# Four places of the second lap and eight of the last lap of each layer cross in 8 MB transfers

## The chip, the cores and the metric

The kernel runs on one core of a Trainium2 chip. The metric is the device time of one execution in microseconds (us), the median over runs. A core has TensorE (PE, matrix products), VectorE (DVE), ScalarE (ACT), GpSimd (POOL) and SyncE (SP), each with an instruction queue of its own; they wait for one another by semaphores. Here SyncE alone issues the transfers from HBM into on-chip memory, and 16 DMA engines carry them out.

## The reference

One sequence of 256 rows by 1024 columns, float32, goes through two layers. Layer 0 has stick-breaking attention, layer 1 sliding-window attention with sinks; each is followed by a hierarchical mixture of experts with 4 groups of 8 experts, of which every token takes two of one group. In the mixture every expert's weights are read:

```python
for g in range(N_GROUPS):
    h = jax.nn.silu(jnp.einsum('td,edf->tef', xt, w_gate[g])) * jnp.einsum('td,edf->tef', xt, w_up[g])
    y = y + jnp.einsum('tef,efd->td', h * combine[:, g, :, None], w_down[g])
```

Gate, up and down matrices of one expert are 1024x512, 1024x512 and 512x1024 numbers of 4 bytes, 6 MB together. With 32 experts in each of two layers that is 384 MB, nearly all of what the kernel reads.

## The kernel before, in words

The weights pass through `ring`, twelve slots of 2 MB (128 partitions by 4096 float32, 16 KB a partition). A layer's experts are taken in 8 laps of four experts. A lap has twelve places, one slot's filling each: places 3e and 3e+1 are the two halves of gate and up of expert e, and place 3e+2 its down matrix. So places 0 to 2 are expert 0, 3 to 5 expert 1, 6 to 8 expert 2, 9 to 11 expert 3. Each lap fills the whole ring once.

PE's program for a lap is `quad`. It gathers the tokens of four experts (`gather`, L1515), and for each expert multiplies by gate and up (`gate_up`, L1532, 32 matmuls a place), by down (L1596, 32 matmuls), and adds the result to the sums in the right rows (`combine`, L1502, one expert late: that of expert e-1 stands between gate/up and down of expert e). Every place is preceded by a wait for its weights: `wait_m` on the semaphore of its slot, `first_landed` for place 0, and `half_landed`, `most_landed` and the slot's own for the parts of place 11. L1562 makes rows for two experts' sums, and L1311 are matmuls that nothing reads and that only keep PE busy before the last expert's. The order of PE's program is written out by hand and the change leaves it alone.

When PE has read a place, POOL (`free_experts`) raises `freed` by one, place after place. SyncE's program fills the ring: it waits until `freed` tells that the slots of the coming places have been read, and issues the transfer. Who raises PE's semaphores depends on the lap:

- Laps 0, 1 and 7 (the first, second and last of a layer) cross in small transfers, by the table `LOADS`: one or two places each, of 2 or 4 MB, with place 0 cut in two and place 11 in three. The transfer raises the semaphore itself when it lands. Lap 1 (`load_second`) has places 0 to 3 cut more finely still. Lap 7 is `load_quad` (L655 to L679).
- Laps 2 to 6 (`LAPS_FEW`) cross in three transfers of 8 MB, four places each (`issue_many`, L572). Here SyncE is told of the landing, by `many_landed`, and raises the places' semaphores by hand (`tell`, L574 to L584). As a program that waits can't issue, `load_few` puts each wait behind the next issue: issue places 0 to 3, tell 8 to 11 of the lap before, issue 4 to 7, tell 0 to 3, issue 8 to 11, tell 4 to 7.

The host packs each lap's weights in the order of its transfers (`expert_slots`, by `loads_of`), so a partition's share of a transfer is one row: 16 KB for one place, 32 KB for two, 64 KB for four. Behind lap 7 SyncE loads the weights of the next attention (`load`, L542), which take slots that lap 7 leaves.

Of the kernel before, what the change touches and what calls it, by code (L numbers as in the profile page):

```python
# [45 lines left out]
RING = 12  # L46
SLOT = 4096
NQ = EXP // QUAD
SLOTS_QUAD = 3 * QUAD
# [41 lines left out]
MOE_AT = ((10, 11, 8, 9, 0, 1, 2, 3, 4, 5, 6, 7), (4, 5, 6, 7, 10, 11, 8, 9, 2, 3, 0, 1))  # L91

LOADS = [(0, 1), (1, 1), (2, 2), (4, 2), (6, 2), (8, 1), (9, 1), (10, 1), (11, 1)]

LAPS_FEW = range(2, NQ - 1)
LOADS_FEW = [(0, 4), (4, 4), (8, 4)]


LOADS_SECOND = [(0, 1), (1, 1), (2, 1), (3, 1)] + LOADS[3:]


def loads_of(lap):
    return LOADS_FEW if lap in LAPS_FEW else LOADS_SECOND if lap == 1 else LOADS


def score_half(m, a):
# [129 lines left out]
def build(nc, x, first_in_, small_in, w_a, w_moe0, w_b, w_moe1, final_norm, out):  # L236
    w_moe = (w_moe0, w_moe1)
    ctx = ExitStack()
    with ctx:
# [133 lines left out]
        gu_first = sem("gu_first")  # L373
# [96 lines left out]
        def slot(b):  # L470
            return ring[:, b, :]
# [61 lines left out]
        def _(sp_):  # L533
# [26 lines left out]
            def load_layer(layer, before):  # L560

                def source(g, s, n):

                    lap = w_moe[layer][bass.ds(g, 1)]
                    return lap[:, P * SLOT * s:P * SLOT * (s + n)].rearrange("a (p n) -> (a p) n", p=P)

                def issue_many(g, its, s, n):

                    src = source(g, s, n)
                    sp_.wait_ge(freed, its * SLOTS_QUAD + (layer * RING + s + n))  # L570
                    b = min(MOE_AT[layer][s:s + n])
                    sp_.dma_start(ring[:, b:b + n, :].rearrange("p b n -> p (b n)"), src  # L572
                                  ).then_inc(many_landed[layer][s // 4], 16)

                def tell(s, count):

                    sp_.wait_ge(many_landed[layer][s // 4], count)
                    for b in dict.fromkeys(SIGNAL[layer][s:s + 4]):
                        sp_.sem_inc(landed[b], 16)  # L579
                    if s == 0:  # L580
                        sp_.sem_inc(first_landed, 16)
                    if s + 4 == SLOTS_QUAD:
                        sp_.sem_inc(half_landed, 16)
                        sp_.sem_inc(most_landed, 16)  # L584

                def load_few(g, its, count, last_told):

                    issue_many(g, its, 0, 4)
                    if last_told is not None:
                        tell(8, last_told)  # L590
                    issue_many(g, its, 4, 4)
                    tell(0, count)
                    issue_many(g, its, 8, 4)
                    tell(4, count)

                def laps(r):

                    def at(g):
                        lit = sp_.snap(r * NQ + g)
                        return sp_.snap(lit + before)  # L600

                    seen = sp_.snap(r * (16 * len(LAPS_FEW)))
                    load_quad(0, at(0), False)
                    load_second(1, at(1), sp_.snap(r * 80 + 80), sp_.snap(r + 1))
                    first = LAPS_FEW[0]
                    load_few(first, at(first), seen + 16, None)
                    with nc.Fori(0, len(LAPS_FEW) - 1, engines=[sp_.engine]) as i:
                        g, count = sp_.snap(i + (first + 1)), sp_.snap(seen + i * 16)
                        load_few(g, at(g), count + 32, count + 16)
                    after = LAPS_FEW[-1] + 1  # L610
                    load_quad(after, at(after), True, sp_.snap(seen + 16 * len(LAPS_FEW)))
                    for g in range(after + 1, NQ):
                        load_quad(g, at(g), True)

                def load_second(g, its, second, copied):

                    half = SLOT // 2
                    place = [slot(MOE_AT[layer][s]) for s in range(4)]
                    src = [source(g, s, 1) for s in range(4)]
                    taken = its * SLOTS_QUAD + layer * RING  # L620
                    block = SLOT // 4
                    sp_.wait_ge(half_psum, T * (layer + 1))
                    sp_.dma_start(ahead, src[0][:, 0:block]).then_inc(ahead_in[layer], 16)
                    sp_.wait_ge(gu_first, its)
                    sp_.dma_start(place[0][:, block:half], src[0][:, block:half]).then_inc(second_in[layer], 16)
                    sp_.wait_ge(freed, taken + 1)
                    sp_.dma_start(place[0][:, half:], src[0][:, half:]).then_inc(landed[MOE_AT[layer][0]], 16)
                    sp_.wait_ge(gu_third, its)
                    sp_.dma_start(place[1][:, 0:half], src[1][:, 0:half]).then_inc(second_in[layer], 16)
                    sp_.wait_ge(freed, taken + 2)  # L630
                    sp_.dma_start(place[1][:, half:], src[1][:, half:]).then_inc(second_in[layer], 16)
                    for s in (2, 3):
                        sp_.wait_ge(freed, taken + (s + 1))
                        sp_.dma_start(place[s], src[s]).then_inc(second_in[layer], 16)
                    for s, n in LOADS_SECOND[4:]:
                        b = MOE_AT[layer][s]
                        sp_.wait_ge(freed, taken + (s + n))
                        if s == SLOTS_QUAD - 1:
                            last = source(g, s, n)
                            m, r = slice(half, 3 * SLOT // 4), slice(3 * SLOT // 4, SLOT)  # L640
                            sp_.dma_start(slot(b)[:, 0:half], last[:, 0:half]).then_inc(half_landed, 16)
                            sp_.dma_start(slot(b)[:, m], last[:, m]).then_inc(most_landed, 16)
                            sp_.dma_start(slot(b)[:, r], last[:, r]).then_inc(landed[b], 16)
                        else:
                            sp_.dma_start(ring[:, b:b + n, :].rearrange("p b n -> p (b n)"), source(g, s, n)
                                          ).then_inc(landed[b], 16)
                        if s == 4:

                            sp_.wait_ge(second_in[layer], second)
                            for told in (1, 2):  # L650
                                sp_.sem_inc(landed[MOE_AT[layer][told]], 16)
                            sp_.wait_ge(ahead_copied[layer], copied)
                            sp_.sem_inc(first_landed, 16)

                def load_quad(g, its, early, last_told=None):  # L655
                    for s, n in LOADS:
                        src = source(g, s, n)
                        b, r = MOE_AT[layer][s], slice(0, SLOT)
                        if s == 2 and last_told is not None:
                            tell(8, last_told)  # L660
                        if s == 0:

                            r = slice(SLOT // 2, SLOT)
                            if early:
                                sp_.wait_ge(gu_first, its)
                            else:
                                sp_.wait_ge(freed, its * SLOTS_QUAD + (layer * RING + 1))
                            sp_.dma_start(slot(b)[:, 0:SLOT // 2], src[:, 0:SLOT // 2]).then_inc(first_landed, 16)
                        sp_.wait_ge(freed, its * SLOTS_QUAD + (layer * RING + s + n))
                        if n == 2:  # L670
                            sp_.dma_start(ring[:, b:b + n, :].rearrange("p b n -> p (b n)"), src
                                          ).then_inc(landed[b], 16)
                            continue
                        if s == SLOTS_QUAD - 1:

                            m, r = slice(SLOT // 2, 3 * SLOT // 4), slice(3 * SLOT // 4, SLOT)
                            sp_.dma_start(slot(b)[:, 0:SLOT // 2], src[:, 0:SLOT // 2]).then_inc(half_landed, 16)
                            sp_.dma_start(slot(b)[:, m], src[:, m]).then_inc(most_landed, 16)
                        sp_.dma_start(slot(b)[:, r], src[:, r]).then_inc(landed[b], 16)  # L679

                return passes(sp_, layer, before, load_quad, None, laps)

# [1082 lines left out]
```

## Time and profile before

| | |
|---|---|
| median of 3 runs | 1083.83 us (1083.39 to 1084.42) |
| the profiled execution: its time | 1084.96 us |
| the profiled execution: its span, first to last instruction | 1082.1 us |
| mean granted TensorE clock | 0.909 of full speed |
| PE busy | 855.5 us (79%) |
| ACT, DVE, POOL busy | 212.4, 162.9, 16.3 us |
| moved by DMA | 433.85 MB, 401 GB/s over the span |

The profile is of one execution. Its span counts from the first to the last instruction of the program, and its time has some 2.9 us more around it. The granted clock is the share of full speed (2.4 GHz) that TensorE was allowed. In the 40 slices of the page each slice is 27 us, and a digit is a busy share in tenths.

### The profile page before, as it was taken

The page shows a single profiled execution, that of the slowest core. Times are in us where ns is not written, and L with a number is a line of the kernel's source. Part 1 is how long each engine was busy: PE and PEld are TensorE (multiplying, and loading weights), DVE is VectorE, ACT ScalarE, POOL GpSimd, SP SyncE. Part 2 cuts the span into 40 slices and gives each one's busy share as a digit, 9 for nine tenths or more (in the row PEclk, how much of TensorE's full clock was granted, in tenths as well). Part 3 has the DMA queues.
Part 4 walks back from the last instruction along what each step waited for, and adds up shares of the span by engine and source line. Part 5 has one row for each costly group of instructions (what it writes and reads, how often), then busy time and mean ns, then how long its engine had stood idle before and what let it go on. Part 6 is the DMA issues. An engine that isn't in the chain of part 4 may idle for free.

```text
span 1082.1 us, 23111 instructions
## 1 busy us (share of the span) xinstructions
PE 855.5 (79%) x10032; PEld 518.9 (48%) x10032; DVE 162.9 (15%) x510; ACT 212.4 (20%) x489; POOL 16.3 (2%) x39
## 2 busy tenths in 40 slices
PE   9999999965867766666879999996584857766686
PEld 4787465633534443434545546653252534433343
DVE  1334230100000000000113613110010000100001
ACT  1122131220211112020212513212020201111021
POOL 0000000000000000000001000000000000000000
PEclk9999999988888888887999999998797988888898
DMA  9981679999999999999999967999999999999997
GB/s 382 427 385 65 253 293 433 441 438 429 431 429 434 446 429 431 431 434 420 432 423 428 430 245 298 427 437 443 434 431 426 436 441 434 431 429 436 420 427 296
DMA packets 19465, 433.85 MB, mean 401 GB/s; under 512 B 2160, under 2 KB 2416, under 8 KB 6000
## 3 DMA queue, kind: packets, MB, share of 16 engines
q1 hardware_dynamic: 19440, 433.51, 94.1%
q8 instruction: 17, 0.28, 0.1%
q14 instruction: 8, 0.07, 0.0%
HBM read 432.45 MB, written 1.05 MB: 401 GB/s over the span
## 4 chain that ended last, share of the span: by engine, by line
DMA 63%; PE 33%; DVE 2%; issue 1%; ACT 0%; SPq 0%; DVEq 0%; ACTq 0%; POOLq 0%
DMA ring<-in_w_moe 63%; PE ps L1386 5%; PE ps L1370 5%; PE ps L1532 5%; PE ps L1596 3%; PE ps L1338 3%; PE ps L1620 3%; PE ps L1515 2%; PE ps L1502 1%; PE ps L1311 1%; PE ps L1562 1%; PE ps L1692 1%; PE ps L1435 1%; PE ps L1423 1%; PE ps L1318 1%
## 5 line engine op out<-in xcount | busy, mean ns | idle before, releaser
L1532 PE MATMUL ps<-ring,xT 128*32 128x256 f32 x4096 | 268.6, 407 | 99.5 <-SPq L579 61.6
L1532 PEld LDWEIGHTS ps<-ring,xT 128*32 128x32 f32 x4096 | 128.8, 116 | 207.1 <-SPq L579 66.4
L1596 PE MATMUL ps<-ring,hT 128*32 128x256 f32 x2048 | 141.2, 421 | 103.9 <-SPq L579 85.7
L1596 PEld LDWEIGHTS ps<-ring,hT 128*32 128x32 f32 x2048 | 66.6, 119 | 170.4 <-issue 114.4
L1173 DVE TENSOR_TENSOR sil<-sil,ps 128x128 f32<-128x128 f32 x64 | 18.4, 288 | 570.2 <-ACT sil L875 570.2
L1515 PE MATMUL ps<-oT,h 128*128 128x128 f32 x512 | 79.5, 294 | 1.1 <-DVE oT L1144 0.7
L1502 PE MATMUL ps<-oT 32*128 32x256 f32 x1024 | 73.3, 400 | 8.1 <-ACT oT L878 8.1
L878 ACT ACTIVATE oT<-ps 128x256 f32<-128x256 f32 x64 | 24.5, 383 | 278.5 <-PE ps L1596 278.5
L1515 PEld LDWEIGHTS ps<-oT,h 128*128 128x128 f32 x512 | 64.1, 193 | 27.0 <-issue 19.4
L875 ACT ACTIVATE sil<-ps 128x128 f32<-128x128 f32 x64 | 17.7, 277 | 287.4 <-PE ps L1532 287.4
L866 ACT ACTIVATE xT<-ps,par 128x128 f32<-128x128 f32 x128 | 47.0, 367 | 102.4 <-PE ps L1515 98.6
L1502 PEld LDWEIGHTS ps<-oT 32*128 32x128 f32 x1024 | 46.3, 184 | 37.8 <-issue 20.7
L1370 PE MATMUL ps<-ring,oT 128*128 128x512 f32 x128 | 56.9, 597 | 0.4 <-DVE oT L1247 0.4
L1386 PE MATMUL ps<-xT,ring 128*128 128x256 f32 x256 | 56.9, 381 | 0.0
L1386 PEld LDWEIGHTS ps<-xT,ring 128*128 128x128 f32 x256 | 48.2, 190 | 7.7 <-issue 1.5
L1311 PE MATMUL ps<-par 128*128 128x256 f32 x192 | 50.0, 397 | 0.0
L1135 DVE TENSOR_TENSOR oT<-par,rank 128x128 f32<-128x128 f32 x68 | 16.1, 277 | 177.1 <-PE ps L1515 177.1
L1311 PEld LDWEIGHTS ps<-par 128*128 128x128 f32 x192 | 33.9, 189 | 13.0 <-issue 9.8
L1370 PEld LDWEIGHTS ps<-ring,oT 128*128 128x128 f32 x128 | 23.7, 190 | 28.5 <-issue 28.5
L1562 PEld LDWEIGHTS ps<-par,oT 128*32 128x32 f32 x1024 | 33.1, 120 | 7.7 <-issue 4.0
L1562 PE MATMUL ps<-par,oT 128*32 128x128 f32 x1024 | 36.7, 286 | 0.0
L1338 PE MATMUL ps<-ring,oT 128*128 128x512 f32 x64 | 29.0, 612 | 0.2 <-DVE oT L983 0.2
(142 smaller groups left out, 460.2 us busy)
## 6 DMA issues: line engine op xcount, KB each, us to landing
ring<-in_w_moe SPq DMA_DIRECT2D x16, 4096.0 KB, 19.1
ring<-in_w_moe SPq DMA_DIRECT2D x26, 2048.0 KB, 24.8
ring<-in_w_moe SPq DMA_DIRECT2D x20, 1024.0 KB, 18.7
ring<-in_w_a SPq DMA_DIRECT2D x7, 2048.0 KB, 20.2
ring<-in_w_b SPq DMA_DIRECT2D x4, 2048.0 KB, 35.2
ring<-in_w_moe SPq DMA_DIRECT2D x14, 512.0 KB, 28.3
ring<-in_first SPq DMA_DIRECT2D x1, 1536.0 KB, 9.1
h<-in_x SPq DMA_DIRECT2D x2, 512.0 KB, 14.6
```

The lines of the kernel that those rows point to most:

```text
L866: nc.scalar.activation(xg[:, k, :], ps[:, B_XG[k % 2], 0:QUAD * CAP], ACT.Copy, scale=gain[:, gi, k:k + 1]).then_inc(xg_done, 1)
L878: nc.scalar.activation(yq, ps[:, B_Y, 0:D // 4], ACT.Copy).then_inc(y_act, 1)
L1311: MM(ps[:, bank, 2 * P:4 * P], ident, par[:, 0:2 * P], start=True, stop=True)
L1338: return MM(ps[:, 4 + 2 * half + t, :], xTa[:, k, P * t:P * (t + 1)], wv, start=k == 0, stop=k == KD - 1)
L1370: last = MM(ps[:, WO_BANKS[layer][i], :], oT[:, m, P * t:P * (t + 1)], w[:, m, :], start=m == 0, stop=m == KD - 1)
L1386: last = MM(ps[:, j, 0:SEQ], w[:, k, c0:c0 + P], xT[:, k, :], start=k == 0, stop=k == KD - 1)
L1502: last = MM(acc[:, t, c, :], selT[r, e % 2, t, :], yq[r, :], start=False, stop=False, skip_group_check=True)
L1515: last = MM(ps[:, B_XG[k % 2], 0:QUAD * CAP], h[:, t, P * k:P * (k + 1)], selg[:, t, :], start=t == 0, stop=t == T - 1)
L1532: last = MM(ps[CAP * j:CAP * (j + 1), B_GU, 0:2 * P].rearrange("p (u f) -> p u f", u=2), xg[:, kk, CAP * e:CAP * (e + 1)], w[:, k, :, P * ...
L1562: last = MM(ps[CAP * c:CAP * (c + 1), B_SEL, at:at + P], selg[:, t, CAP * (e0 + x):CAP * (e0 + x + 1)], ident, start=True, stop=True, skip ...
L1596: last = MM(ps[CAP * c:CAP * (c + 1), B_Y, 0:256], hT[:, b, CAP * j:CAP * (j + 1)], w[:, j, 256 * c:256 * (c + 1)], start=j == 0, stop=j = ...
L1620: last = MM(ps[:, 6 + i % 2, :], xT[:, k, P * t:P * (t + 1)], w[:, k, :], start=k == 0, stop=k == KD - 1)
```

## The change

Places 8 to 11 of lap 1 become one transfer of 8 MB (`issue_many`) in place of six; SyncE tells of them in `load_few` of lap 2, behind the issue of its places 0 to 3. `load_few` has no special first case any more, and its loop takes all five laps 2 to 6. Lap 7 gets a function of its own, `load_last`: places 0 to 3 and 4 to 7 cross in one transfer of 8 MB each instead of two (of place 0), one, one, one and one; places 8 to 11 cross as before, four places in six transfers, through `load_place`. `load_quad` serves lap 0 alone and does there what it did. The number of bytes is the same.

```diff
@@ -96,11 +96,12 @@
 LOADS_FEW = [(0, 4), (4, 4), (8, 4)]
 
 
-LOADS_SECOND = [(0, 1), (1, 1), (2, 1), (3, 1)] + LOADS[3:]
+LOADS_SECOND = [(0, 1), (1, 1), (2, 1), (3, 1), (4, 2), (6, 2), (8, 4)]
+LOADS_LAST = LOADS_FEW[:2] + LOADS[5:]
 
 
 def loads_of(lap):
-    return LOADS_FEW if lap in LAPS_FEW else LOADS_SECOND if lap == 1 else LOADS
+    return {0: LOADS, 1: LOADS_SECOND, NQ - 1: LOADS_LAST}.get(lap, LOADS_FEW)
 
 
 def score_half(m, a):
@@ -583,34 +584,51 @@
                         sp_.sem_inc(half_landed, 16)
                         sp_.sem_inc(most_landed, 16)
 
-                def load_few(g, its, count, last_told):
+                def load_few(g, its, count):
 
                     issue_many(g, its, 0, 4)
-                    if last_told is not None:
-                        tell(8, last_told)
+                    tell(8, count)
                     issue_many(g, its, 4, 4)
                     tell(0, count)
                     issue_many(g, its, 8, 4)
                     tell(4, count)
 
+                def load_last(g, its, count):
+
+                    issue_many(g, its, 0, 4)
+                    tell(8, count)
+                    issue_many(g, its, 4, 4)
+                    tell(0, count)
+                    for s, n in LOADS_LAST[2:]:
+                        sp_.wait_ge(freed, its * SLOTS_QUAD + (layer * RING + s + 1))
+                        load_place(g, s)
+                    tell(4, count)
+
+                def load_place(g, s):
+
+                    b, src, half = MOE_AT[layer][s], source(g, s, 1), SLOT // 2
+                    if s == SLOTS_QUAD - 1:
+                        m, r = slice(half, 3 * SLOT // 4), slice(3 * SLOT // 4, SLOT)
+                        sp_.dma_start(slot(b)[:, 0:half], src[:, 0:half]).then_inc(half_landed, 16)
+                        sp_.dma_start(slot(b)[:, m], src[:, m]).then_inc(most_landed, 16)
+                        sp_.dma_start(slot(b)[:, r], src[:, r]).then_inc(landed[b], 16)
+                    else:
+                        sp_.dma_start(slot(b), src).then_inc(landed[b], 16)
+
                 def laps(r):
 
                     def at(g):
                         lit = sp_.snap(r * NQ + g)
                         return sp_.snap(lit + before)
 
-                    seen = sp_.snap(r * (16 * len(LAPS_FEW)))
-                    load_quad(0, at(0), False)
+                    seen = sp_.snap(r * (16 * (len(LAPS_FEW) + 1)))
+                    load_quad(0, at(0))
                     load_second(1, at(1), sp_.snap(r * 80 + 80), sp_.snap(r + 1))
                     first = LAPS_FEW[0]
-                    load_few(first, at(first), seen + 16, None)
-                    with nc.Fori(0, len(LAPS_FEW) - 1, engines=[sp_.engine]) as i:
-                        g, count = sp_.snap(i + (first + 1)), sp_.snap(seen + i * 16)
-                        load_few(g, at(g), count + 32, count + 16)
-                    after = LAPS_FEW[-1] + 1
-                    load_quad(after, at(after), True, sp_.snap(seen + 16 * len(LAPS_FEW)))
-                    for g in range(after + 1, NQ):
-                        load_quad(g, at(g), True)
+                    with nc.Fori(0, len(LAPS_FEW), engines=[sp_.engine]) as i:
+                        g, count = sp_.snap(i + first), sp_.snap(seen + i * 16)
+                        load_few(g, at(g), count + 16)
+                    load_last(NQ - 1, at(NQ - 1), sp_.snap(seen + 16 * (len(LAPS_FEW) + 1)))
 
                 def load_second(g, its, second, copied):
 
@@ -633,17 +651,13 @@
                         sp_.wait_ge(freed, taken + (s + 1))
                         sp_.dma_start(place[s], src[s]).then_inc(second_in[layer], 16)
                     for s, n in LOADS_SECOND[4:]:
+                        if n == 4:
+                            issue_many(g, its, s, n)
+                            continue
                         b = MOE_AT[layer][s]
                         sp_.wait_ge(freed, taken + (s + n))
-                        if s == SLOTS_QUAD - 1:
-                            last = source(g, s, n)
-                            m, r = slice(half, 3 * SLOT // 4), slice(3 * SLOT // 4, SLOT)
-                            sp_.dma_start(slot(b)[:, 0:half], last[:, 0:half]).then_inc(half_landed, 16)
-                            sp_.dma_start(slot(b)[:, m], last[:, m]).then_inc(most_landed, 16)
-                            sp_.dma_start(slot(b)[:, r], last[:, r]).then_inc(landed[b], 16)
-                        else:
-                            sp_.dma_start(ring[:, b:b + n, :].rearrange("p b n -> p (b n)"), source(g, s, n)
-                                          ).then_inc(landed[b], 16)
+                        sp_.dma_start(ring[:, b:b + n, :].rearrange("p b n -> p (b n)"), source(g, s, n)
+                                      ).then_inc(landed[b], 16)
                         if s == 4:
 
                             sp_.wait_ge(second_in[layer], second)
@@ -652,31 +666,20 @@
                             sp_.wait_ge(ahead_copied[layer], copied)
                             sp_.sem_inc(first_landed, 16)
 
-                def load_quad(g, its, early, last_told=None):
+                def load_quad(g, its):
                     for s, n in LOADS:
-                        src = source(g, s, n)
-                        b, r = MOE_AT[layer][s], slice(0, SLOT)
-                        if s == 2 and last_told is not None:
-                            tell(8, last_told)
+                        b, src = MOE_AT[layer][s], source(g, s, n)
                         if s == 0:
-
-                            r = slice(SLOT // 2, SLOT)
-                            if early:
-                                sp_.wait_ge(gu_first, its)
-                            else:
-                                sp_.wait_ge(freed, its * SLOTS_QUAD + (layer * RING + 1))
+                            sp_.wait_ge(freed, its * SLOTS_QUAD + (layer * RING + 1))
                             sp_.dma_start(slot(b)[:, 0:SLOT // 2], src[:, 0:SLOT // 2]).then_inc(first_landed, 16)
+                            sp_.dma_start(slot(b)[:, SLOT // 2:], src[:, SLOT // 2:]).then_inc(landed[b], 16)
+                            continue
                         sp_.wait_ge(freed, its * SLOTS_QUAD + (layer * RING + s + n))
                         if n == 2:
                             sp_.dma_start(ring[:, b:b + n, :].rearrange("p b n -> p (b n)"), src
                                           ).then_inc(landed[b], 16)
-                            continue
-                        if s == SLOTS_QUAD - 1:
-
-                            m, r = slice(SLOT // 2, 3 * SLOT // 4), slice(3 * SLOT // 4, SLOT)
-                            sp_.dma_start(slot(b)[:, 0:SLOT // 2], src[:, 0:SLOT // 2]).then_inc(half_landed, 16)
-                            sp_.dma_start(slot(b)[:, m], src[:, m]).then_inc(most_landed, 16)
-                        sp_.dma_start(slot(b)[:, r], src[:, r]).then_inc(landed[b], 16)
+                        else:
+                            load_place(g, s)
 
                 return passes(sp_, layer, before, load_quad, None, laps)
 
```

On SyncE the change moves issues past waits. The rows below are SyncE's program, in which L645 to L643 are the end of lap 1 of layer 0 and L572 places 0 to 3 and 4 to 7 of lap 2; many_landed0j is the landing of the j-th transfer of 8 MB of a lap in layer 0, and a wait is shown at the next instruction. Before:

```order
L645 DMA ring<-in_w_moe 128x8192 [waits freed]
L637 REGISTER_ALU
L645 DMA ring<-in_w_moe 128x4096 [waits freed]
...
L641 DMA ring<-in_w_moe 128x2048 [waits freed]
L642 DMA ring<-in_w_moe 128x1024
L643 DMA ring<-in_w_moe 128x1024
L570 ISA
L572 DMA ring<-in_w_moe 128x16384 [waits freed]
L570 REGISTER_ALU
L572 DMA ring<-in_w_moe 128x16384 [waits freed]
```

And now, where L659 is places 6 and 7, the first L573 places 8 to 11 of lap 1, and the others are places 0 to 3 and 4 to 7 of lap 2:

```order
L659 DMA ring<-in_w_moe 128x8192 [waits freed]
L571 REGISTER_ALU
L573 DMA ring<-in_w_moe 128x16384 [waits freed]
L628 UNCONDITIONAL_BRANCH
L628 ISA
L573 ISA [waits freed]
L573 DMA ring<-in_w_moe 128x16384
L578 ISA
L571 REGISTER_ALU [waits many_landed02]
L573 ISA [waits freed]
L573 DMA ring<-in_w_moe 128x16384
```

The transfers of places 8, 9, 10 and the three parts of 11 have become one, and the wait for its landing (many_landed02) now stands ahead of the issue of places 4 to 7 of lap 2.

The second place is SyncE's last lap of layer 0. Before, L668 to L679 issue place 0 in two parts and place 1, L671 (three alike) places 2 to 7, and the rest is places 8 to 11:

```order
L668 DMA ring<-in_w_moe 128x2048 [waits gu_first]
L669 ISA
L679 DMA ring<-in_w_moe 128x2048 [waits freed]
L669 REGISTER_ALU
L679 DMA ring<-in_w_moe 128x4096 [waits freed]
L669 REGISTER_ALU [waits many_landed02]
L671 DMA ring<-in_w_moe 128x8192 [waits freed]
...
L677 DMA ring<-in_w_moe 128x2048 [waits freed]
...
L527 TENSOR_LOAD npass [waits routed]
...
L542 DMA ring<-in_w_b 128x2048 [waits freed]
```

And now, with the two L573 for places 0 to 3 and 4 to 7, L616 for places 8, 9 and 10, and L612 for the first part of 11:

```order
L573 DMA ring<-in_w_moe 128x16384 [waits freed]
L578 ISA
L571 REGISTER_ALU [waits many_landed02]
L573 DMA ring<-in_w_moe 128x16384 [waits freed]
L603 REGISTER_ALU [waits many_landed00]
L616 DMA ring<-in_w_moe 128x4096 [waits freed]
L603 REGISTER_ALU
...
L612 DMA ring<-in_w_moe 128x2048 [waits freed]
...
L528 TENSOR_LOAD npass [waits many_landed01,routed]
...
L543 DMA ring<-in_w_b 128x2048 [waits freed]
```

Places 8 to 11 are now issued behind the landing of places 0 to 3 (many_landed00), and the next attention's weights (in_w_b) behind that of places 4 to 7 (many_landed01).

## Rows read from the trace of the kernel before

**Rows 1.** The page: 40 slices of 27 us, DMA busy and rate, the queue, the chain's shares.

```profile
DMA  9981679999999999999999967999999999999997
GB/s 382 427 385 65 253 293 433 441 438 429 431 429 434 446 429 431 431 434 420 432 423 428 430 245 298 427 437 443 434 431 426 436 441 434 431 429 436 420 427 296
...
DMA 63%; PE 33%; DVE 2%; issue 1%; ACT 0%; SPq 0%; DVEq 0%; ACTq 0%; POOLq 0%
```

**Rows 2.** Chain of waits: start us, us, what (of a transfer: issue, time to landing).

```profile
200.09 33.57 DMA ring<-in_w_moe
...
466.36 38.24 DMA ring<-in_w_moe
...
520.19 43.16 DMA ring<-in_w_moe
```

**Rows 3.** PE by time, lap 6 of layer 0, from expert 0's gate.

```profile
466.14 1.07 PE L1532 MATMUL ps<-ring,xT 128*32 128x256 f32 x16 [1.51 <-SPq L581]
...
476.76 1.91 PE L1532 MATMUL ps<-ring,xT 128*32 128x256 f32 x32
485.32 3.37 PE L1532 MATMUL ps<-ring,xT 128*32 128x256 f32 x32 [6.65 <-SPq L579]
...
495.08 1.15 PE L1502 MATMUL ps<-oT 32*128 32x256 f32 x16
```

**Rows 4.** PE by time, lap 7 of layer 0.

```profile
522.62 1.07 PE L1532 MATMUL ps<-ring,xT 128*32 128x256 f32 x16
...
537.94 1.93 PE L1596 MATMUL ps<-ring,hT 128*32 128x256 f32 x32
543.67 4.94 PE L1532 MATMUL ps<-ring,xT 128*32 128x256 f32 x64 [3.79 <-DMA ring<-in_w_moe]
...
564.54 0.71 PE L1502 MATMUL ps<-oT 32*128 32x256 f32 x8 [0.50 <-ACT oT L878]
```

**Rows 5.** SyncE's issues by time, end of lap 1, layer 0: start us, us, count.

```profile
175.50 5.99 SPq L645 DMA_DIRECT2D ring<-in_w_moe  x4
...
185.02 0.42 SPq L643 DMA_DIRECT2D ring<-in_w_moe  x1
```

**Rows 6.** Line 645 at 175.50 (places 6, 7); line 643 (end of place 11), both layers.

```profile
DMA to landing us min/median/max: 19.1/19.1/19.1
...
DMA to landing us min/median/max: 28.9/29.1/29.4
```

**Rows 7.** PE by time, laps 1 and 2 of layer 0, from expert 2's gate and up.

```profile
204.52 3.64 PE L1532 MATMUL ps<-ring,xT 128*32 128x256 f32 x64
208.09 1.15 PE L1502 MATMUL ps<-oT 32*128 32x256 f32 x16
209.22 1.93 PE L1596 MATMUL ps<-ring,hT 128*32 128x256 f32 x32
...
222.25 1.15 PE L1502 MATMUL ps<-oT 32*128 32x256 f32 x16 [0.50 <-ACT oT L878]
...
233.96 1.94 PE L1532 MATMUL ps<-ring,xT 128*32 128x256 f32 x16 [8.76 <-SPq L581]
```

**Rows 8.** PE by time, layer 1: laps 6 and 7.

```profile
994.13 2.36 PE L1532 MATMUL ps<-ring,xT 128*32 128x256 f32 x20 [6.56 <-SPq L579]
...
1052.44 6.53 PE L1532 MATMUL ps<-ring,xT 128*32 128x256 f32 x64 [3.80 <-DMA ring<-in_w_moe]
...
1073.32 1.15 PE L1502 MATMUL ps<-oT 32*128 32x256 f32 x16 [0.51 <-ACT oT L878]
```

**Rows 9.** PE in windows behind three stalls: us, PE busy (x), PEclk, DMA share, GB/s.

```profile
485.32:488.62 3.30, 3.30 (x33) 0.55 0.87 377
543.67:548.53 4.86, 4.86 (x64) 0.73 1.01 428
1052.44:1058.90 6.46, 6.46 (x64) 0.55 1.04 441
```

## The prediction, made before the changed kernel was run

> **What bounds the kernel now.** I read the page first. TensorE is busy 79% of the span, but the chain that ended last is 63% transfers and 33% TensorE, and the 40 slices say where: in the laps of experts the DMA engines are 9 tenths busy or more at 420 to 446 GB/s, and only about the two attentions do they fall to 65 to 298 GB/s [rows 1]. So a layer's laps are bound by the stream of weights, and the attentions and laps 0 and 1 by PE. The stretch to study is where one takes over from the other.
>
> The chain of waits gives the stream's pace: it shows a transfer as its issue and its time to landing. In layer 0 places 0 to 3 of lap 2 land at 200.09 + 33.57 = 233.66, places 8 to 11 of lap 6 at 466.36 + 38.24 = 504.60 [rows 2]. Fourteen transfers of 8 MB lie between, so one takes 270.94 / 14 = 19.35 us. Each lands some 38 us after its issue because another is always queued ahead of it. They land strictly in turn, so a transfer issued late costs nothing as long as one is still queued ahead of it.
>
> PE by time then shows the other side. In a lap of 8 MB transfers PE stops for each: 1.51 us for places 0 to 3, 6.65 us for places 4 to 7 [rows 3], and once more for 8 to 11. In lap 7 it starts expert 0 without a stop, has done place 5 (L1596) at 537.94 + 1.93, and waits 3.79 us for place 6 until 543.67; the last combine begins at 564.54, close behind the last landing at 520.19 + 43.16 = 563.35 [rows 2, 4]. In lap 7 PE takes the weights nearly as they land.
>
> **The change part by part.** The sum is made against the profiled execution (span 1082.1, time 1084.96, 1.1 us over the median of 1083.83); its difference is applied to the median.
>
> Fewer transfers. In lap 1 of layer 0 places 6 and 7, issued at 175.50, land 19.1 later at 194.6, and the last part of place 11, issued at 185.02, lands 29.4 later at 214.4 [rows 5, 6]: 19.8 us for places 8 to 11, against 19.35 in one transfer. The gain is 0.45 us; in layer 1 it is about 0.4 (its last part takes 28.9 instead of 29.4 from an issue as close behind). In lap 7 places 0 to 7 cross from 504.6 to about 543.63, where PE's wait for place 6 ends [rows 4], 39.0 us, against 38.7 in two: 0.3 us. So the stream gains about 0.75 us a layer. None of these rows shows a larger cost per transfer.
>
> Lap 1, the new wait. Expert 2's down (place 8) starts at 209.22 [rows 7]. Now it must wait until all of 8 to 11 have landed, at 194.6 + 19.35 = 213.95, some 0.1 us more until SyncE has told. That is a stall of 4.8 us, and behind a stall the clock is low for a while, for 1.3 to 2.9 us more (below). What hides it is the 8.76 us that PE waits for lap 2 [rows 7], which shrink by 0.45: of 8.3 us, 6.1 to 7.7 are used. It stays hidden, barely. Without that cover the same 6 to 8 us would be on the path. Behind SyncE's wait for that landing stands the issue of places 4 to 7 of lap 2: it moves from 208 to 214, with places 0 to 3 queued and 19 us to run. No hole in the stream.
>
> Lap 7, places 0 to 3. They land at 504.60 - 0.45 + 19.35 = 523.5 and are told 0.3 us later (233.66 to 233.96 is such a case). PE came for place 0 at 522.62, now 0.45 earlier, so it waits 1.6 us. Lap 6 had a stop of 1.51 us there, and its expert 1 had finished gate at 476.76 + 1.91 = 478.67, leaving 6.65 us until the next landing [rows 3]. Lap 7 will be the same. Hidden.
>
> Lap 7, places 4 to 7: here is the price. PE can't start the up half of expert 1 (place 4) before all four places have landed. In lap 6 this was at 485.32, so in lap 7 it is three transfers later: 485.32 - 0.45 + 58.06 = 542.93. Before, PE was by then through places 4 and 5; now it has them still to do, beside places 6 to 11. From the start of place 4 to the combine before expert 2's down is 495.08 - 485.32 = 9.76 us in lap 6 [rows 3], a slow start after the stall included. From that combine to the lap's last is 222.25 - 208.09 = 14.16 us in lap 1, where nothing was waited for but ACT and DVE [rows 7]. Together 23.92 us, so the last combine begins at 542.93 + 23.92 = 566.85 instead of 564.54: 2.31 us later. The last weights land at 563.35 - 0.75 = 562.6, before PE wants them. The end of the lap is now PE's.
>
> Layer 1 alike: 994.13 - 0.4 + 58.06 + 23.92 = 1075.71 against 1073.32 [rows 8], 2.39 us. Layer 0's loss reaches layer 1 whole, since from lap 7 to lap 1 of the next layer PE sets the pace. Sum so far: 4.7 us.
>
> SyncE's queue at lap 7. The wait for places 0 to 3 stands ahead of the issue of 8 to 11 (now at 524, places 4 to 7 then queued, 19 us to run). The wait for 4 to 7 stands ahead of the next attention's weights, which move from 525.5 to about 544, with places 8 to 11 queued until 562.6. PE wants them only after the lap. The final gains wait likewise behind layer 1's lap 7. I take nothing for all three.
>
> The clock. After a stall PE works for some us at the lower level, 1.2 instead of 2.4 GHz. 32 matmuls took 3.37 us instead of 1.9 at 485.32, a loss of 1.5, with 0.55 of full speed granted [rows 3, 9]. Against 3.64 for 64 matmuls at full clock [rows 7], 64 took 4.94 at 543.67 with 0.73 granted, a loss of 1.3, and 6.53 at 1052.44 with 0.55 granted, a loss of 2.9, after the same 3.8 us of waiting [rows 4, 8, 9]. The 9.76 us hold the loss of 1.5. That of 2.9 cost nothing before, because the last landing came later; now PE sets the end and pays it. Per layer this term lies between -0.2 and +1.4. I take +0.4, the mean of the three rows (1.9) less 1.5. The Trainium skill says of the same (TensorE: Matmul & The Clock Gate, Part 1) that the number of slow matmuls differs from run to run of one kernel; the rows above agree in that like stalls have unlike losses, and by it the time after would also spread more than the 1 us of before.
>
> Sum: 2.3 + 2.4 + 0.8 = 5.5 us. The profiled execution would be 1090.5, the median 1083.83 + 5.5 = 1089.3.
>
> **The rivals.** A: the stream alone sets the end. Then only the 0.75 us a layer count: 1082.3. It decides if PE's work from the landing of places 4 to 7 to the last quarter of place 11 fits into the 19.8 us in which 8 to 11 cross. For it speaks that the page shows TensorE idle a fifth of the time, and the DMA engines full [rows 1]. Against it, the 23.92 us less the last quarter, some 22.8, come from stretches of the same program. The Trainium skill (Perfetto Trace Analysis, DMA Optimizations) advises larger transfers where a kernel is bound by DMA, and splitting them, so that some can start sooner, where the DMA engines are mostly idle. By it this stream is a case for larger ones, and the time would be A's; the rows agree that larger is faster, but by 0.45 us in 19.8.
>
> B: the clock stays low longer in both layers, as at 1052.44: 1.4 us more in each instead of 0.4, so 7.5 in all, 1091.3. For it: one of three rows. It comes from the same place as the forecast.
>
> C: lap 1's stall isn't covered. Its 4.8 us and a loss of 2.9 leave 0.6 us, and if SyncE told late, or PE lost another 2 us, places 8 to 11 of lap 2 would be freed later. But they are issued only behind the landing of 0 to 3 (233.66 before), and PE is through by about 230 by these figures, so a hole opens only from a delay of over 3 us more. It would give 1 to 3 us a layer, some 1093.
>
> **How the numbers follow.** Forecast with the clock between its bounds 0.67, B 0.2, C 0.03, A 0.1. The forecast alone spans 4.7 - 0.4 to 4.7 + 2.8, 1088.1 to 1091.3; the range goes a little below for a lap end that is 0.3 to 0.4 us quicker in each layer than lap 1's pattern, and above for B: 1087.4 to 1091.8. What this kernel's measurement tells from no change is about 0.2%, 2.2 us. A's 1.5 us lie within that, and a third of A's chance goes to a stream that gains more than the landings show: faster 0.03. Same: the rest of A, and a little for losses under 2.2 us, 0.09. Slower 0.88.
>
> **What would show it.** In the profile after: in each lap 7 PE stopped 1.6 us before L1532 by SyncE, then 6.6 us before the second half of expert 1 by SyncE at about 543, and no stop for a DMA in L1532 or L1596 after that; the last combine at about 567 and, from the start of layer 1's laps, everything 2.3 us later; in lap 1 a stop of 4.8 us before L1596 of expert 2, and the wait for lap 2 cut from 8.8 to about 2. Transfers of 8 MB 36 instead of 30. It is wrong if PE still waits for the parts of place 11, if the stream shows a pause between 500 and 563, or if the last combine comes earlier than 564.

## The result

The changed kernel takes 1089.41 us in the median of 6 runs (1088.49 to 1090.82), against 1084.33 of the kernel before, run beside it (1083.39 to 1085.84). The ratio is 1.0046, with a 95% interval of 1.0036 to 1.0057: slower by 4 to 6 us. Forecast were 1089.3 and slower. The profiled execution took 1090.17, with a span of 1087.2 where before had 1082.1.

The page of the changed kernel shows little of the loss. These are its lines for the rate in 40 slices and for the chain's shares:

```profile
GB/s 384 425 380 77 255 298 431 446 432 434 434 432 432 436 432 436 432 434 434 418 425 431 373 250 303 446 429 437 439 429 432 432 441 432 427 432 441 436 414 233
...
DMA 62%; PE 34%; DVE 2%; issue 1%; ACT 0%; SPq 0%; DVEq 0%; POOL 0%; POOLq 0%; ACTq 0%
```

The rates in the laps are what they were [rows 1], the chain has a percent less of transfers and one more of TensorE. What has changed is seen where a layer ends. First the chain of waits, as in [rows 2]: issue, time to landing.

```profile
199.90 32.52 DMA ring<-in_w_moe
...
465.10 38.23 DMA ring<-in_w_moe
503.79 38.24 DMA ring<-in_w_moe
...
542.11 3.58 PE ps L1535 x32
```

Before, the chain of lap 7 ran through the transfer of place 11's last part, issued at 520.19, and came to PE at 563.4. Now it leaves the transfers at 503.79 + 38.24 = 542.03, the landing of places 4 to 7, and stays with PE until the layer's end. PE by time in lap 7 of layer 0, to be read beside [rows 4] (L1535, L1599, L1505 are gate/up, down and combine, L1314 the matmuls that keep PE busy):

```profile
522.94 1.07 PE L1535 MATMUL ps<-ring,xT 128*32 128x256 f32 x16 [1.29 <-SPq L582]
...
533.56 1.91 PE L1535 MATMUL ps<-ring,xT 128*32 128x256 f32 x32
542.11 3.58 PE L1535 MATMUL ps<-ring,xT 128*32 128x256 f32 x32 [6.64 <-SPq L580]
...
552.08 1.15 PE L1505 MATMUL ps<-oT 32*128 32x256 f32 x16
553.22 1.93 PE L1599 MATMUL ps<-ring,hT 128*32 128x256 f32 x32
...
563.81 1.93 PE L1599 MATMUL ps<-ring,hT 128*32 128x256 f32 x32
566.25 1.15 PE L1505 MATMUL ps<-oT 32*128 32x256 f32 x16 [0.51 <-ACT oT L881]
```

PE stands 6.64 us in the middle of expert 1, told by SyncE, and has no stop for a transfer after that. The last combine begins at 566.25 instead of 564.54. Layer 1's end, for [rows 8]:

```profile
996.51 3.37 PE L1535 MATMUL ps<-ring,xT 128*32 128x256 f32 x32 [6.56 <-SPq L580]
...
1054.55 3.36 PE L1535 MATMUL ps<-ring,xT 128*32 128x256 f32 x32 [6.56 <-SPq L580]
...
1078.46 1.15 PE L1505 MATMUL ps<-oT 32*128 32x256 f32 x16 [0.50 <-ACT oT L881]
```

Here the last combine is 5.14 us later than at 1073.32. From it to the end of the span there are 8.7 us, and there were 8.8 before.

### The profile page after: what moved, and what is told of

The parts are those of the page before. It is cut to its first block, busy times and chain, and to the rows that moved or that the text cites. A ratio compares the mean times of both kernels' runs of the same rounds, so it can differ in the third digit from the quotient of the medians.

```text
span 1087.2 us, 23113 instructions
## 1 busy us (share of the span) xinstructions
PE 857.2 (79%) x10032; PEld 520.4 (48%) x10032; DVE 162.9 (15%) x510; ACT 212.7 (20%) x489; POOL 16.3 (1%) x39
## 4 chain that ended last, share of the span: by engine, by line
DMA 62%; PE 34%; DVE 2%; issue 1%; ACT 0%; SPq 0%; DVEq 0%; POOL 0%; POOLq 0%; ACTq 0%
DMA ring<-in_w_moe 62%; PE ps L1535 6%; PE ps L1389 5%; PE ps L1373 5%; PE ps L1599 3%; PE ps L1341 3%; PE ps L1623 3%; PE ps L1518 2%; PE ps L1505 2%; PE ps L1314 1%; PE ps L1695 1%; PE ps L1565 1%; PE ps L1438 1%; PE ps L1426 1%; PE ps L1321 1%
## 5 line engine op out<-in xcount | busy, mean ns | idle before, releaser
L1535 PE MATMUL ps<-ring,xT 128*32 128x256 f32 x4096 | 266.3, 403 | 95.7 <-SPq L580 79.2
L1599 PE MATMUL ps<-ring,hT 128*32 128x256 f32 x2048 | 144.3, 429 | 111.4 <-SPq L580 93.8
L1535 PEld LDWEIGHTS ps<-ring,xT 128*32 128x32 f32 x4096 | 127.4, 115 | 201.3 <-SPq L580 85.0
L1599 PEld LDWEIGHTS ps<-ring,hT 128*32 128x32 f32 x2048 | 68.1, 120 | 178.7 <-issue 125.6
L1505 PE MATMUL ps<-oT 32*128 32x256 f32 x1024 | 73.3, 400 | 8.1 <-ACT oT L881 8.1
L1505 PEld LDWEIGHTS ps<-oT 32*128 32x128 f32 x1024 | 46.2, 184 | 40.0 <-issue 22.8
L1314 PE MATMUL ps<-par 128*128 128x256 f32 x192 | 50.0, 396 | 0.0
L1314 PEld LDWEIGHTS ps<-par 128*128 128x128 f32 x192 | 33.8, 189 | 13.1 <-issue 9.8
L1565 PEld LDWEIGHTS ps<-par,oT 128*32 128x32 f32 x1024 | 35.9, 127 | 8.2 <-issue 4.8
L1565 PE MATMUL ps<-par,oT 128*32 128x128 f32 x1024 | 39.3, 300 | 0.0
```

The source lines that it names most:

```text
L1314: MM(ps[:, bank, 2 * P:4 * P], ident, par[:, 0:2 * P], start=True, stop=True)
L1505: last = MM(acc[:, t, c, :], selT[r, e % 2, t, :], yq[r, :], start=False, stop=False, skip_group_check=True)
L1535: last = MM(ps[CAP * j:CAP * (j + 1), B_GU, 0:2 * P].rearrange("p (u f) -> p u f", u=2), xg[:, kk, CAP * e:CAP * (e + 1)], w[:, k, :, P * ...
L1565: last = MM(ps[CAP * c:CAP * (c + 1), B_SEL, at:at + P], selg[:, t, CAP * (e0 + x):CAP * (e0 + x + 1)], ident, start=True, stop=True, skip ...
L1599: last = MM(ps[CAP * c:CAP * (c + 1), B_Y, 0:256], hT[:, b, CAP * j:CAP * (j + 1)], w[:, j, 256 * c:256 * (c + 1)], start=j == 0, stop=j = ...
```

## The experiments

Each was timed beside the kernel before, whose median over these runs is 1084.35 us. One theory was to be tested, that all of the loss is made at places 4 to 7 of lap 7, against rivals that put it into lap 1, into places 0 to 3, into SyncE's queue or into the transfers themselves.

**Lap 1's part alone.** Lap 7 crosses as before, under the old waits.

```diff
-LOADS_LAST = LOADS_FEW[:2] + LOADS[5:]
+LOADS_LAST = LOADS
...
```

> Lap 1's places 8 to 11 in one 8 MB transfer, lap 7 as in the kernel before. My theory (the whole loss is made in lap 7, where PE must wait for places 4 to 7 as one and then has more work left than places 8 to 11 take to cross): PE stops some 4.5 us before expert 2's down in lap 1, but the wait for lap 2 shrinks from 8.8 to about 1 or 2 us and pays for it; the stream gains 0.4 us a layer, so 0.8 us less than before, 1083.5. Rival 'lap 1' (its stall of 4 to 5 us and the slow clock behind it reach the path): 2 to 5 us more than before, 1086 to 1089.

Measured: 1083.08 us (11 runs), ratio 0.9991 (0.9982 to 1.0000). The stall in lap 1 costs nothing. PE by time at the end of lap 1 and the start of lap 2 in this kernel, whose L1609 is down and L1545 gate/up:

```profile
213.87 3.28 PE L1609 MATMUL ps<-ring,hT 128*32 128x256 f32 x32 [5.20 <-SPq L580]
...
233.32 1.59 PE L1545 MATMUL ps<-ring,xT 128*32 128x256 f32 x16 [2.12 <-SPq L582]
```

It waits 5.20 us for places 8 to 11, and then only 2.12 for lap 2 instead of 8.76 [rows 7]. The cover that was counted on was used, and was enough.

**Lap 7's part alone.** Lap 1 crosses as before.

```diff
-LOADS_SECOND = [(0, 1), (1, 1), (2, 1), (3, 1), (4, 2), (6, 2), (8, 4)]
+LOADS_SECOND = [(0, 1), (1, 1), (2, 1), (3, 1)] + LOADS[3:]
...
```

> Lap 1 as in the kernel before, lap 7 as in the changed one. My theory: all of the loss, and without lap 1's gain of 0.4 us a layer: 1089.4 + 0.8, about 1090. Rival 'lap 1': the loss shrinks to 2 us or less, below 1086.5.

Measured: 1090.96 us (5 runs), ratio 1.0058 (1.0045 to 1.0072). All of the loss is here, and lap 1's gain is missing.

**Places 4 to 7 of lap 7 split in two.** Places 0 to 3 stay one transfer.

```diff
-LOADS_LAST = LOADS_FEW[:2] + LOADS[5:]
+LOADS_LAST = LOADS_FEW[:1] + LOADS[3:]
...
                     issue_many(g, its, 0, 4)
                     tell(8, count)
-                    issue_many(g, its, 4, 4)
-                    tell(0, count)
-                    for s, n in LOADS_LAST[2:]:
...
-                    tell(4, count)
+                    for s, n in LOADS_LAST[1:]:
+                        if s == 8:
+                            tell(0, count)
...
+                        if n == 2:
+                            b = MOE_AT[layer][s]
+                            sp_.dma_start(ring[:, b:b + n, :].rearrange("p b n -> p (b n)"), source(g, s, n)
+                                          ).then_inc(landed[b], 16)
...
```

> The changed kernel, but lap 7's places 4 to 7 cross in two transfers of 4 MB that raise their own signals; places 0 to 3 stay one of 8 MB told by SyncE, places 8 to 11 are still issued behind its landing. My theory: PE again has places 4 and 5 done when 6 and 7 land, the lap ends with the stream, and what is left is the stream's gain of 0.4 and about 0.15 us a layer: about 1083.2. Rival 'places 0 to 3' (their late telling, 1.3 us of PE's time, is part of the loss): about 1 to 1.5 us a layer more than before, 1086. Rival 'queue' (the loss comes from places 8 to 11 being issued late): as slow as the changed kernel, 1089.

Measured: 1082.94 us (11 runs), ratio 0.9984 (0.9975 to 0.9993). The whole loss is gone with the one transfer, and what is left beats both kernels, if by little. PE by time in its lap 7 (L1541 is gate/up, L1605 down, L1511 combine):

```profile
542.22 3.66 PE L1541 MATMUL ps<-ring,xT 128*32 128x256 f32 x64 [1.95 <-DMA ring<-in_w_moe]
...
552.00 1.93 PE L1541 MATMUL ps<-ring,xT 128*32 128x256 f32 x32 [0.50 <-DMA ring<-in_w_moe]
...
556.89 1.93 PE L1541 MATMUL ps<-ring,xT 128*32 128x256 f32 x32 [1.46 <-DMA ring<-in_w_moe]
...
561.93 0.64 PE L1605 MATMUL ps<-ring,hT 128*32 128x256 f32 x8 [0.54 <-DMA ring<-in_w_moe]
563.07 1.15 PE L1511 MATMUL ps<-oT 32*128 32x256 f32 x16 [0.50 <-ACT oT L887]
```

At 542.22, just where the changed kernel begins place 4, this one begins place 6, and from there it waits for one transfer after the other, as before. The edit also takes SyncE out of the way of these signals, as the two transfers raise their own. That is not what was gained: in the chain of the changed kernel SyncE's part lies between 542.03 and 542.11, 0.08 us.

**The changed kernel without the matmuls that keep PE busy.**

```diff
-WARM_LAST = (3, 3, 0)
+WARM_LAST = (0, 0, 0)
```

> The changed kernel without the twelve matmuls before expert 3's gate and up that keep PE busy (2 x 1.49 us a lap, nothing reads them). My theory: PE sets the end of lap 7 in the changed kernel, so 2.98 us less of its work there are 3.0 us less in each layer, as far as the stream allows it (place 11's last part lands at 561.8, which lets about 2.9 of the 3.0 through); laps 0 and 1 of each layer are PE's too, and give up to 3 us each where nothing covers them: 1083.5 or less. Rival 'the stream is slower' (the loss sits in the transfers): the end of lap 7 doesn't move, 1089 less only what laps 0 and 1 give.

Measured: 1090.39 us (5 runs), ratio 1.0053 (1.0039 to 1.0066). This expectation failed in the total. Laps 0 and 1 gave nothing: SyncE issues places 4 and 5 of lap 1 at 166.77 where the changed kernel does at 166.80, and though places 8 to 11 are issued 3.3 us sooner (180.55 for 183.84), PE comes by them no sooner, at 214.10 for 213.24. The end of lap 7 did move, from 24.14 us between the resumption and the last combine to 564.74 - 542.99 = 21.75, by 2.4 of the 3.0 us expected. But right behind the loop PE stood still, waiting for no semaphore:

```profile
564.74 1.15 PE L1505 MATMUL ps<-oT 32*128 32x256 f32 x16 [0.51 <-ACT oT L881]
566.70 0.98 PE L1321 MATMUL ps<-par,h 128*128 128x128 f32 x7 [0.81 <-DVE h L1190]
572.16 1.11 PE L1321 MATMUL ps<-par,h 128*128 128x128 f32 x4 [4.48 <-issue]
```

The changed kernel has no such stop. Behind it PE was slow for a while too: the 32 matmuls of L1695, next in its program, took 7.86 us from 574.14, where the changed kernel's took 7.15. With instructions removed the program is shorter, so code lies elsewhere. The trace's DMA view has a packet of the instruction queue between 569.5 and 569.75, inside the stop; the changed kernel has one there too, between 571.5 and 571.75, but PE works on. That makes a fetch of code likely as the cause of the 4.48 us; it isn't shown. The next two runs avoid the stop.

**The same matmuls, but short, in the changed kernel and in the one before.** All twelve instructions stay.

```diff
-                    MM(ps[:, bank, 2 * P:4 * P], ident, par[:, 0:2 * P], start=True, stop=True)
+                    MM(ps[:, bank, 2 * P:2 * P + 8], ident, par[:, 0:8], start=True, stop=True)
```

> The changed kernel; the matmuls that only keep PE busy stay in place, all twelve instructions, but work on 8 columns instead of 256 (nothing reads them). So the code has the same length as in the changed kernel, other than where they were taken out. My theory (PE sets the end of lap 7): their 2 x 1.49 us shrink to about 2 x 0.5, each layer ends about 2 us sooner from the landing of places 4 to 7 on (22 instead of 24.1 us), and no code is fetched at another place: 1089.4 - 4 = 1085.4. Rival 'stream': no change at the end of lap 7, 1089. Rival 'clock' (the pauses put PE on the lower clock, which eats what is gained): 1088.

> The same shortening in the kernel before, as the control. My theory: there the stream sets the end of lap 7, PE waits longer for the last parts of place 11 and nothing is gained: 1084.3, within 0.7. Rival (PE sets the end there too): 1080.

Measured: 1086.91 us (10 runs), ratio 1.0022 (1.0013 to 1.0032), and 1084.32 (11 runs), ratio 1.0002 (0.9993 to 1.0011). The same shortening takes 2.5 us off the changed kernel and nothing off the one before: at the end of a layer the first is bound by PE, the second by the stream. It is less than the 4 us expected, because the short ones take 0.84 us a group and not 0.5, which is 0.72 less than the 1.56 of the long ones, 2.9 us in all. PE by time in the changed kernel with short ones, and then in the one before with them:

```profile
543.25 3.64 PE L1535 MATMUL ps<-ring,xT 128*32 128x256 f32 x32 [5.27 <-SPq L580]
546.82 1.59 PE L1505 MATMUL ps<-oT 32*128 32x256 f32 x16
...
557.53 0.84 PE L1314 MATMUL ps<-par 128*128 128x8 f32 x6
...
566.36 1.15 PE L1505 MATMUL ps<-oT 32*128 32x256 f32 x16 [0.50 <-ACT oT L881]
```

```profile
555.18 0.83 PE L1311 MATMUL ps<-par 128*128 128x8 f32 x6
558.12 1.93 PE L1532 MATMUL ps<-ring,xT 128*32 128x256 f32 x32 [2.11 <-DMA ring<-in_w_moe]
```

In the first the resumption to the last combine is 23.11 us, 1.0 less than 24.14, of which the combine at 1.59 instead of 1.15, still on the lower clock, took back 0.4. In layer 1 it is 22.28 us (1053.77 to 1076.05) against 23.91, 1.6 less. Only this stretch can be compared in layer 0: in this execution PE resumed 1.1 us later than in the changed kernel (543.25 for 542.11), as it had done already in lap 1 (214.36 for 213.24), and so layer 0 ended at 566.36, no sooner than 566.25. By layer 1's end it is 2.4 us ahead (1076.05 for 1078.46), much as the medians are (2.5). In the second the wait for place 10 grows by what was cut, to 2.11 us.

**A late issue of the next weights.** Made from the kernel with places 4 to 7 split.

```diff
-                load(B_AT[i], w_b[i], its, MOE_AT[0].index(B_AT[i]) + 1, KD * 256 if i == 0 else SLOT)
+                load(B_AT[i], w_b[i], its, 8 if i == 0 else MOE_AT[0].index(B_AT[i]) + 1,
+                     KD * 256 if i == 0 else SLOT)
```

> The kernel with places 4 to 7 of lap 7 split in two (1082.94 in the last call), but SyncE issues the next attention's weights only when PE has read place 7 of layer 0's lap 7, some 20 us later than there (at about 546 instead of 527). My theory: the queue of transfers is full until 562, so the late issue costs nothing: 1082.9. Rival 'queue' (an issue behind a wait leaves the stream with a pause): 2 to 20 us more.

Measured: 1082.38 us (11 runs), ratio 0.9980 (0.9971 to 0.9989), not to be told from 1082.94. SyncE's issue of these weights, first with the split alone and then in this kernel:

```profile
526.93 9.05 SPq L543 DMA_DIRECT2D ring<-in_w_b  x3
```

```profile
547.81 1.28 SPq L543 DMA_DIRECT2D ring<-in_w_b  x3
```

Moved by 21 us, more than the 18 by which the changed kernel moves it (543.28 for 525.54 before), they cost nothing: places 8 to 11 are in flight until the last part of place 11 lands at 525.5 + 36.6 = 562.1.

**Places 8 to 11 of lap 7 in one transfer too.**

```diff
-LOADS_LAST = LOADS_FEW[:2] + LOADS[5:]
+LOADS_LAST = LOADS_FEW
...
-                    for s, n in LOADS_LAST[2:]:
-                        sp_.wait_ge(freed, its * SLOTS_QUAD + (layer * RING + s + 1))
-                        load_place(g, s)
+                    issue_many(g, its, 8, 4)
                     tell(4, count)
+                    tell(8, count8)
...
```

> The changed kernel with lap 7's places 8 to 11 in one transfer of 8 MB too, told by SyncE. By the same arithmetic: PE waits for all four until 542.0 + 19.35 + 0.1 = 561.5, then has from expert 2's down to the last combine 222.25 - 209.22 = 13.0 us and about 1.9 us for the slow clock (as in lap 1, 213.24 to 228.49: 15.25 us), so the last combine begins at 576.7 instead of 566.25, 10.5 us later in each layer: 1089.4 + 21 = 1110. Rival 'overhead' (fewer transfers pay at this place, or PE catches up): under 1100.

Measured: 1109.49 us (4 runs), ratio 1.0228 (1.0212 to 1.0243). The arithmetic holds at a price five times as large. Its last waits of layer 0 (L1601 is down, L1507 combine):

```profile
561.88 3.64 PE L1601 MATMUL ps<-ring,hT 128*32 128x256 f32 x32 [8.19 <-SPq L580]
...
577.31 1.15 PE L1507 MATMUL ps<-oT 32*128 32x256 f32 x16 [0.50 <-ACT oT L883]
```

From PE's resumption to the last combine it is 577.31 - 561.88 = 15.43 us where 15.25 were expected.

## Why the prediction was right, step by step

**The stream's gain.** Four places in one transfer were put at 19.35 us instead of 19.8, places 0 to 7 of lap 7 at 38.7 instead of 39.0. In lap 1 of the changed kernel places 6 and 7 land at 174.66 + 19.1 = 193.8 and places 8 to 11 at 183.84 + 29.2 = 213.0: 19.3. In the chain above, lap 6's last transfer lands at 465.10 + 38.23 = 503.33 and places 4 to 7 of lap 7 at 542.03: 38.70. Lap 1's part alone gained 1.0 us by its ratio, the interval reaching from 2.0 to nothing; forecast were 0.85.

**Lap 1 covered.** In the changed kernel itself the stop before place 8 was 4.33 us (4.8 forecast; the weights landed 0.9 sooner than the 213.95 of the forecast), the slow start after it is seen in 3.64 for the 32 matmuls, and the wait for lap 2 was cut to 1.22 (forecast about 2, bounds 0.6 to 2.2). The rows, for [rows 7]:

```profile
213.24 3.64 PE L1599 MATMUL ps<-ring,hT 128*32 128x256 f32 x32 [4.33 <-SPq L580]
...
228.49 1.15 PE L1505 MATMUL ps<-oT 32*128 32x256 f32 x16 [0.51 <-ACT oT L881]
...
232.67 1.07 PE L1535 MATMUL ps<-ring,xT 128*32 128x256 f32 x16 [1.22 <-SPq L582]
```

So of a cover of 8.76 us 1.2 were left. Rival C had a hole in the stream open only from a delay of over 3 us more, and no run came to that.

**Places 0 to 3 of lap 7 covered.** A stop of 1.6 us was forecast and 1.29 measured; the kernel with places 4 to 7 split has the same stop and none of the loss.

**Places 4 to 7, the price.** PE was to resume at 542.93 and need 23.92 us to the last combine. It resumed at 542.11 and needed 24.14, and 23.91 in layer 1. The resumption is 0.8 sooner, and all of that was there before the first merged transfer: places 6 and 7 of lap 1 landed at 193.8, where the kernel before, and with it the forecast, has 194.6. The change doesn't touch them. Four of the kernels have the same transfers up to this point, and in their profiled executions PE resumed at 542.11 (the changed kernel), 542.44, 542.99 and 543.25; the forecast lies between them, and the changed kernel's 0.8 us is of the size of that spread. The end of layer 0 is therefore 1.71 us later, not 2.31. The weights were there before PE wanted them, as forecast: the last part of place 11, issued at 525.29, took 36.5 us and landed at 561.8, and PE's down matmuls of that expert began at 563.81.

**The clock.** This term was sized too large. Forecast were 0.4 us a layer over the pattern of lap 6; measured is 0.2 in layer 0 (3.58 for 32 matmuls instead of 3.37) and nothing in layer 1 (3.36). Rival B, the long stay on the lower clock as at 1052.44, didn't occur in the profiled execution. These windows answer to [rows 9]:

```profile
542.11:545.62 3.51, 3.51 (x32) 0.52 1.01 429
1054.55:1057.84 3.29, 3.29 (x32) 0.55 0.98 418
```

Something near it did occur in lap 1's part alone, where 64 matmuls behind a stop of 4.44 us took 5.97, a loss of 2.3, again where the stream covers it. After stops of 3.8 to 8.7 us the loss on 32 to 64 matmuls was between 1.2 and 2.9 us over these kernels. After stops of about 2 us it was mostly nothing, but not always. With places 4 to 7 split, the 64 matmuls behind 1.95 us took 3.66. In the same lap of the kernel with the late issue, whose PE program is the same, they took 5.35 behind 1.97, and the granted clock over them was 0.68 (against 1.00 just before the stop and in the split kernel):

```profile
542.35 5.35 PE L1542 MATMUL ps<-ring,xT 128*32 128x256 f32 x64 [1.97 <-DMA ring<-in_w_moe]
```

The Trainium skill (TensorE: Matmul & The Clock Gate, Part 1) says that the number of slow matmuls differs from run to run of one kernel; this pair, one PE program with like stops, agrees. That the times of the changed kernel would spread more by it wasn't seen: 2.3 us over 6 runs, and before 2.5 over as many.

**From layer 0 to layer 1.** The total came as near as it did partly by luck. Layer 0 ended 1.71 later and not 2.31, and lap 1 of layer 1 began 1.7 later, but at lap 6 PE resumed 2.38 later (996.51 for 994.13) where 1.71 less the gain of 0.4 was due. The transfer of place 3 in lap 1 was issued 1.70 us later than before, at 673.35 for 671.65, and landed 2.8 later: it took 13.4 us, not 12.3. The view of that one issue, first before, then after:

```profile
L634 SPq DMA_DIRECT2D ring<-in_w_moe x1: 327/327/327, 671.7 to 671.7; - x1
...
DMA to landing us min/median/max: 12.3/12.3/12.3
```

```profile
L652 SPq DMA_DIRECT2D ring<-in_w_moe x1: 328/328/328, 673.4 to 673.4; - x1
...
DMA to landing us min/median/max: 13.4/13.4/13.4
```

Nothing in the change touches this transfer or those just ahead of it. Why it took 1.1 us longer stays open; it is of the size by which runs of one kernel differ. So 0.8 us for the landing in layer 0 and 0.6 for the clock were forecast too high, 1.1 here too low. Without the last the sum would have been about 1.4 us too high, 5.5 for 4.1, still inside the range.

**Rival A** (the stream alone sets the end) fell with the pair of short matmuls: work taken from PE made the changed kernel faster, and the one before not. The Trainium skill (Perfetto Trace Analysis, DMA Optimizations) gives both halves of this, that larger transfers suit a kernel bound by DMA and that splitting lets some start sooner. Its condition for splitting is that the DMA engines are mostly idle. In this case they were full, and splitting places 4 to 7 still won 6 us, because at a layer's end what counts is the work left behind each landing, and not the mean load.

## What to carry to other kernels

Where a consumer drains a full stream, look at the last transfers one by one. All the work that has to wait for a large one must fit into the crossing of those behind it; where it doesn't, split that one. Here 24.1 us of PE's work stood behind a landing with 19.8 us of transfers to come (542.03 to 561.8). In this stream larger transfers gain 2% of their crossing, 0.45 us in 19.8, and can be had wherever the consumer stands at a later wait anyway; compare the new stall, slow clock included, with that wait before merging. To ask which side sets an end, shorten work that nothing reads on one side, in both kernels, and leave the instructions in place.

## What the runs showed of the hardware that was not expected

Taking 384 instructions out of the execution (192 matmuls and 192 weight loads) brought a stop of 4.48 us in straight code behind the loop, while the DMA engines moved 418 GB/s, and no smaller total (1090.39 us for 1089.41). The same matmuls cut to 8 of 256 columns brought no such stop. Six of them took 0.84 us instead of 1.56: with 32 times fewer columns they still cost more than half. And a stop of about 2 us was followed by no slow matmul in one execution and by a loss of 1.7 us in another.
